# Key products between the first norm's transposes, its bias added by TensorE, and the loads in another order

### What is the reference?

```python
def _layer_norm(x, g, b):
    y = (xf - mu) * lax.rsqrt(var + LN_EPS)
    return (y * g + b)

h = _layer_norm(concatenate([meta_b, x], axis=1), ln0_g, ln0_b)     # 1040 rows of 1024
...
proj = jnp.einsum('bld,dn->bln', h, w_in)                           # k and v: 16 blocks of 128 columns
xp, qkv, z, b_logit, a_logit, gate_pool, gate_delta = jnp.split(proj, cuts, axis=-1)
qkv = jax.nn.silu(_causal_depthwise_conv(qkv.astype(f32), conv_w.astype(f32)))
beta = jax.nn.sigmoid(b_logit.astype(f32))
g = -jnp.exp(a_log.astype(f32)) * jax.nn.softplus(a_logit.astype(f32) + dt_bias.astype(f32))
o = _gated_delta_rule_chunked(padt(q), padt(k), padt(v), padt(beta), padt(g))[:, pad:]
...
h = _layer_norm(ALPHA * h + mix, ln1_g[i], ln1_b[i])                 # then the experts and a last norm
```

### Which lines change?

The column pieces become 272, 384 and 384 wide. In the norm, PE no longer waits for a bias from DVE: the transposes of four slices open an accumulation, and a product of the bias's parts (16 rows) with a mask spread over four slices of 128 columns adds to it. The spread masks come from DRAM, from a copy that the kernel makes first. Only the core's own rows still get their bias on DVE, after the last tile. ACT and DVE make the parts of the first two weight blocks in the steps of tiles 3 and 4. Behind the transposes of tiles 4 to 8, PE makes one thing each: piece 0 of block 0, the logits of piece 0, piece 0 of block 1, the logits of piece 1, piece 1 of block 0. There are four buffers for row tiles instead of three, and two PSUM buffers for transposes instead of three. The first four row tiles are asked for at once on SP's queue, the constants on ACT's queue; the masks of GpSimd that the norm doesn't need come after the first tile and after the last. The next stage makes what is left of blocks 0 and 1, and its small gate products stand one block later. `mask_spread` holds the row mask as (tile, 16, 8 x 128), written by the host.

```diff
@@ -56,7 +56,7 @@
...
-BOUNDS = (0, 348, 696, T)
+BOUNDS = (0, N_META + 2 * P, N_META + 5 * P, T)
...
@@ -178,50 +178,74 @@
...
+    EARLY = {4: (("block", 0, 0),), 5: (("logits", 0),), 6: (("block", 1, 0),), 7: (("logits", 1),), 8: (("block", 0, 1),)}
+    TAKE_ROWS = {LAG + 5: 0, LAG + 7: 1}
+    SPLIT_AT = {3: 0, 4: 1}
...
-        X = [room[0][:, u * D:(u + 1) * D] for u in range(3)]
-        H = [room[0][:, (3 + u) * D:(4 + u) * D] for u in range(2)]
+        X = [room[0][:, u * D:(u + 1) * D] for u in range(4)]
+        H = [room[0][:, (4 + u) * D:(5 + u) * D] for u in range(2)]
...
+        spread = [ph.sb(f"mask_spread{u}", [2 * DB, DB, P], F32R) for u in range(2)]
+        bias_rows, bias_lo = (room[1][0:2 * DB, 2 * D + u * P:2 * D + (u + 1) * P] for u in range(2))
+        bias_hi, bias_parts = (ph.sb(n, [2 * DB, P], F32R) for n in ("bias_hi", "bias_parts"))
...
-        TP = [ph.ps(f"t{u}", [P, DB, P]) for u in range(LAG)]
...
+        quarters = lambda t: t.rearrange("p u (b t) -> p u b t", t=P)
+        TP = [quarters(k["X"][:]), quarters(k["M"][:, PIECES - 1:PIECES + 1, :])]
+        wba, LG = ph.sb("wba", [P, DB, 16]), [kv_bank(k, 1, 1)[0:16, 0:size_of(c)] for c in range(PIECES - 1)]
+        WH, WL = k["WH"], k["WL"]
+        weights = (k["w_kv"][0][:], k["second_w_kv"])
+        gain_in, consts_in, x_in, wba_in = ph.sem("gain_in"), ph.sem("consts_in"), ph.sems("x_in", len(X)), ph.sem("wba_in")
+        copied, spread_in, rows_in = ph.sem("spread_copied"), ph.sems("spread_in", len(spread)), ph.sem("bias_rows_in")
+        sig = {n: ph.sem(n) for n in ("var", "std", "rstd", "normed", "gained", "t", "hi", "lo", "bias_hi", "bias", "h_own", "window", "ident", "ba_hi", "ba_lo", "ba_mm", "ba_rows",
+                                      "wh", "wl")}
...
-
-        logits_at = {LAG + -(-(BOUNDS[c + 1] - N_META) // P): c for c in range(PIECES - 1)}
-        LAST = max(logits_at) + 1
+        columns = lambda t, n: t[:, :, first_of(n):first_of(n) + rows_of(n)].rearrange("p (u b) t -> p u b t", u=2)
+        tiles_for = lambda c: -(-(BOUNDS[c + 1] - N_META) // P) + 1
...
         @block.sync
         def _(sp):
-            for n in range(TILES):
-                if n >= 3:
-                    sp.wait_ge(sig["normed"], n - 2)
+            def load_rows(n):
+                if n >= len(X):
+                    sp.wait_ge(sig["normed"], n - len(X) + 1)
...
-                sp.dma_start(X[n % 3][0:r, :], io["x"][t0:t0 + r, :]).then_inc(x_in[n % 3], 16)
...
+                sp.dma_start(X[n % len(X)][0:r, :], io["x"][t0:t0 + r, :]).then_inc(x_in[n % len(X)], 16)
+            def load_mask(n):
+                if n >= len(spread):
+                    sp.wait_ge(sig["t"], n - len(spread) + 1)
+                u = n % len(spread)
+                sp.dma_start(spread[u][:].bitcast(F32), io["mask_copy"][n].rearrange("k (b t) -> k b t", t=P)).then_inc(spread_in[u], 16)
+            for n in range(len(X)):
+                load_rows(n)
+            sp.wait_ge(copied, 16)
+            for n in range(len(spread)):
+                load_mask(n)
+            load_block(sp, k, io, "w_kv", 0)
+            sp.dma_start(k["second_w_kv"], io["w_kv"][1].rearrange("p (b c) -> p b c", c=P)).then_inc(k["second_in"], 16)
+            load_rows(len(X))
+            for n in range(len(X) + 1, TILES):
+                load_rows(n)
+                load_mask(n - 3)
+            for n in range(TILES - 3, TILES):
+                load_mask(n)
+            sp.wait_ge(sig["wl"], 1)
+            load_block(sp, k, io, "w_kv", 2)
...
         @block.vector
         def _(dve):
...
             def statistics(n):
-                r, x = rows_of(n), X[n % 3]
-                dve.wait_ge(x_in[n % 3], 16 * (n // 3 + 1))
+                r, x = rows_of(n), X[n % len(X)]
+                dve.wait_ge(x_in[n % len(X)], 16 * (n // len(X) + 1))
...
@@ -239,19 +263,14 @@
...
-            def add_bias(n):
...
             def lo_part(n):
-                r, cols = rows_of(n), slice(first_of(n), first_of(n) + rows_of(n))
...
-                nc.vector.tensor_tensor(k["hT_lo"][:, :, cols], TP[n % LAG][:, :, 0:r], k["hT_hi"][:, :, cols].bitcast(F32),
+                nc.vector.tensor_tensor(columns(k["hT_lo"], n), TP[n % 2][:, :, :, 0:rows_of(n)], columns(k["hT_hi"], n).bitcast(F32),
...
+            def weights_lo(u):
+                dve.wait_ge(sig["wh"], u + 1)
+                nc.vector.tensor_tensor(WL[u][:], weights[u], WH[u][:].bitcast(F32), ALU.subtract).then_inc(sig["wl"], 1)
...
             for n in range(TILES + LAG):
...
@@ -264,8 +283,13 @@
...
-                if 1 <= n <= TILES:
-                    add_bias(n - 1)
+                if n - 1 in SPLIT_AT:
+                    weights_lo(SPLIT_AT[n - 1])
+            dve.wait_ge(consts_in, 32)
+            dve.wait_ge(sig["t"], TILES)
+            nc.vector.scalar_tensor_tensor(out=k["h_own"][:], in0=bias, scalar=mask[:, TILES - 1:], in1=k["h_own"][:],
+                                           op0=ALU.mult, op1=ALU.add).then_inc(sig["h_own"], 1)
+            dve.wait_ge(sig["h_own"], 1)
...
         @block.scalar
         def _(act):
@@ -276,29 +300,42 @@
...
-                nc.scalar.activation(h_of(n)[0:r, :], X[n % 3][0:r, :], ACT.Identity, bias=shift[u][0:r], scale=rstd[u][0:r]).then_inc(sig["normed"], 1)
+                nc.scalar.activation(h_of(n)[0:r, :], X[n % len(X)][0:r, :], ACT.Identity, bias=shift[u][0:r], scale=rstd[u][0:r]).then_inc(sig["normed"], 1)
...
             def hi_part(n):
-                r, cols = rows_of(n), slice(first_of(n), first_of(n) + rows_of(n))
...
+                win = lambda first, size: k["hT_win"][:, :, first:first + size].rearrange("p (u b) t -> p u b t", u=2)
...
-                    nc.scalar.copy(k["hT_win"][:, :, 0:LEAD], TP[n % LAG][:, :, P - LEAD:P]).then_inc(sig["window"], 1)
+                    nc.scalar.copy(win(0, LEAD), TP[n % 2][:, :, :, P - LEAD:P]).then_inc(sig["window"], 1)
...
-                    nc.scalar.copy(k["hT_win"][:, :, LEAD:WIN], TP[n % LAG][:]).then_inc(sig["window"], 1)
...
+                    nc.scalar.copy(win(LEAD, OWN), TP[n % 2]).then_inc(sig["window"], 1)
+                nc.scalar.copy(columns(k["hT_hi"], n), TP[n % 2][:, :, :, 0:rows_of(n)]).then_inc(sig["hi"], 1)
+            act.dma_start(io["mask_copy"], io["mask_spread"]).then_inc(copied, 16)
+            for half in range(2):
+                act.dma_start(bias_rows[half * DB:(half + 1) * DB, :], io["ln0_b"].rearrange("(b p) -> b p", p=P)).then_inc(rows_in, 16)
+            act.dma_start(gain, row_bcast(io["ln0_g"])).then_inc(gain_in, 16)
+            act.dma_start(wba[:], io["w_ba"].rearrange("p (b c) -> p b c", c=16)).then_inc(wba_in, 16)
+            act.dma_start(mask[:], io["row_mask"]).then_inc(consts_in, 16)
+            act.dma_start(bias, row_bcast(io["ln0_b"])).then_inc(consts_in, 16)
+            act.wait_ge(rows_in, 32)
+            nc.scalar.copy(bias_hi[:], bias_rows).then_inc(sig["bias_hi"], 1)
+            for n in range(LAG + TILES):
+                if n >= LAG:
...
-                if n - 4 in logits_at:
-                    c = logits_at[n - 4]
+                if n in SPLIT_AT:
+                    u = SPLIT_AT[n]
+                    act.wait_ge((k["w_kv_in"][0], k["second_in"])[u], 16)
+                    nc.scalar.copy(WH[u][:], weights[u]).then_inc(sig["wh"], 1)
+                if n in TAKE_ROWS:
+                    c = TAKE_ROWS[n]
...
-                    nc.scalar.copy(k["ba"][:, PAD + BOUNDS[c]:PAD + BOUNDS[c + 1]], LG[c % 2][0:16, 0:size_of(c)]).then_inc(sig["ba_rows"], 1)
+                    nc.scalar.copy(k["ba"][:, PAD + BOUNDS[c]:PAD + BOUNDS[c + 1]], LG[c]).then_inc(sig["ba_rows"], 1)
...
         @block.gpsimd
@@ -306,41 +343,61 @@
...
-            masks.lower()
...
+            pool.wait_ge(sig["bias_hi"], 1)
+            masks.ch.step(nc.gpsimd.tensor_tensor(bias_lo, bias_rows, bias_hi[:].bitcast(F32), ALU.subtract))
+            masks.select(bias_rows, ALU.is_ge, 0.0, DB - 1, [[0, P]], -1)
+            masks.select(bias_lo, ALU.is_ge, 0.0, -DB, [[0, P]], 1)
+            nc.gpsimd.tensor_tensor(bias_parts[:], bias_rows, bias_lo, ALU.add).then_inc(sig["bias"], 1)
+            pool.wait_ge(gain_in, 16)
             for n in range(TILES):
...
+                if n == 0:
+                    masks.lower()
+            masks.same()
+            masks.between()
+            masks.compact()
...
         @block.tensor
         def _(pe):
+            def early(what, *which):
+                if what == "logits":
+                    c, = which
+                    pe.wait_ge(sig["lo"], tiles_for(c))
+                    pe.wait_ge(sig["ba_lo"], 1)
+                    if c:
+                        pe.wait_ge(sig["ba_rows"], c)
+                    logits(nc, k, LG[c], c).then_inc(sig["ba_mm"], 1)
+                else:
+                    u, c = which
+                    pe.wait_ge(sig["lo"], tiles_for(c))
```

(109 more changed lines are left out.)

### Where does the old version spend its time?

One profiled execution on the slowest core, in us unless ns is written; L12 is line 12 of the kernel. 1 busy time (PEld: TensorE's weight loads), 2 busy tenths in 40 slices (PEclk: granted clock), 3 DMA queues, 4 the chain that ended last, 5 costly groups with the idle time before them and its releaser, 6 DMA issues. The chain is left out here.

```text
span 987.7 us, 13513 instructions; the slowest of 8 cores (974.6 to 987.7 us)
## 1 busy us (share of the span) xinstructions
PE 800.4 (81%) x5154; PEld 575.4 (58%) x5154; DVE 573.9 (58%) x1247; ACT 259.7 (26%) x539; POOL 290.8 (29%) x290
## 2 busy tenths in 40 slices
PE   1699999999899879999989796666766676767766
PEld 1479999999899758888854592222322232223322
DVE  5935866768834446677742376464646465654444
ACT  3535243323243532223210124121212121211111
POOL 5520112200000035677700043333433323342320
PEclk9999999999988777889989799888798878787788
DMA  6262222332278611111559659999999999999995
GB/s 197 64 85 73 68 46 52 71 72 86 24 253 273 193 51 36 31 40 36 180 199 322 209 197 342 335 343 335 336 340 337 342 338 343 333 337 339 334 344 187
DMA packets 64675, 200.63 MB, mean 203 GB/s; under 512 B 31188, under 2 KB 37844, under 8 KB 46692
## 3 DMA queue, kind: packets, MB, share of 16 engines
q0 software_dynamic: 18432, 134.23, 39.8%
q1 hardware_dynamic: 37348, 63.32, 21.5%
q10 hardware_dynamic: 8832, 2.23, 1.0%
HBM read 194.21 MB, written 5.55 MB: 202 GB/s over the span
## 5 line engine op out<-in xcount | busy, mean ns | idle before, releaser
L1565 PE MATMUL peer_acc<-peer_rows,peer_diag 128*128 128x512 f32 x176 | 94.5, 698 | 37.4 <-ACT peer_diag L1605 37.4
L1565 PE MATMUL peer_acc<-kT,peer_diag 128*128 128x512 f32 x168 | 90.7, 689 | 40.9 <-ACT peer_diag L1605 40.9
L1565 PE MATMUL peer_acc<-vT,peer_diag 128*128 128x512 f32 x168 | 89.5, 681 | 34.3 <-ACT peer_diag L1605 34.1
L1565 PEld LDWEIGHTS peer_acc<-peer_rows,peer_diag 128*128 128x128 f32 x176 | 38.6, 225 | 93.1 <-issue 47.1
L1565 PEld LDWEIGHTS peer_acc<-kT,peer_diag 128*128 128x128 f32 x168 | 36.2, 223 | 94.0 <-ACT peer_diag L1605 50.8
L1565 PEld LDWEIGHTS peer_acc<-vT,peer_diag 128*128 128x128 f32 x168 | 35.9, 221 | 85.8 <-ACT peer_diag L1605 43.4
L1657 DVE SCALAR_TENSOR_TENSOR peer_rows<-peer_rows,h_own 128x1024 f32<-128x1024 f32 x44 | 53.5, 1226 | 55.1 <-DMA peer_rows<-in_peer_uv,peer_idx 55.0
L1600 ACT ACTIVATE peer_gelu<-peer_hid 128x4 f32<-128x4 f32 (+2 forms) x36 | 7.4, 206 | 284.7 <-DVE vT L1657 98.0
L1657 DVE SCALAR_TENSOR_TENSOR kT<-kT,h_own 128x1024 f32<-128x1024 f32 x42 | 51.1, 1224 | 53.1 <-DMA kT<-in_peer_uv,peer_idx 53.0
L1657 DVE SCALAR_TENSOR_TENSOR vT<-vT,h_own 128x1024 f32<-128x1024 f32 x42 | 51.1, 1226 | 51.8 <-DMA vT<-in_peer_uv,peer_idx 51.7
L539 PE MATMUL kv_m<-hT_hi,kv_wh 128*128 128x348 f32 x360 | 81.2, 333 | 0.0
(11 more groups left out here) (329 smaller groups left out, 1432.1 us busy)
## 6 DMA issues: line engine op xcount, KB each, us to landing
own_wg<-in_w_gates SPq DMA_DIRECT2D x8, 1024.0 KB, 8.1
w_kv<-in_w_kv SPq DMA_DIRECT2D x15, 512.0 KB, 4.5
w_own<-in_w_own SPq DMA_DIRECT2D x10, 512.0 KB, 5.8
own_w<-in_w_own SPq DMA_DIRECT2D x10, 512.0 KB, 5.6
kT<-in_x SPq DMA_DIRECT2D x8, 512.0 KB, 4.5
vT<-in_w_branches SPq DMA_DIRECT2D x1, 4096.0 KB, 22.2
mix_w_out<-in_w_out SPq DMA_DIRECT2D x1, 4096.0 KB, 16.2
kT<-in_w_query SPq DMA_DIRECT2D x4, 1024.0 KB, 27.0
```

The lines of the kernel that those rows point to most:

```text
L1565: last = nc.tensor.matmul(ACC[:, c, :], DIAG[s % DIAGS][:], ROWS[s % RING][:, D + c * 512:D + (c + 1) * 512], start=False, stop=s == SLOTS ...
```

### How fast was the old version?

| | us |
|---|---|
| time, median of 3 runs (lowest to highest) | 989.21 (988.93 to 993.64) |
| span of the profiled execution's slowest core (core 5) | 987.7 |
| span of the other cores | 974.6 to 983.5 |
| PE busy, of the span | 800.4 (81%) |
| DVE busy | 573.9 (58%) |
| ACT, POOL busy | 259.7, 290.8 |

### Did it help?

About level: a run takes 0.38% more time than it did.

| | before | after |
|---|---|---|
| time, median of 20 runs (us) | 990.56 | 993.62 |
| ratio of times, 95% interval | | 1.0038 (1.0022 to 1.0053) |
| span of the profiled slowest core | 987.7 | 990.5 |

The kernel is slower by 0.4%. Forecast were 982.5 us and faster. The ratio and its interval leave disturbed runs out.

A forecast was written before the change was run, and what follows sets the result against it. ScalarE and VectorE were taken to pace the first norm, and gapless TensorE the first keys-and-values blocks behind it. Saving 10, less 2 for the norm's end and 1 for gates, gives 7 us less: 982.5 us, range 978 to 987.5.

The forecast's parts named there:

- The saving: Keys-and-values stage: three of six pieces of the first two blocks, 72 TensorE products, taken out, about 10 us.
- The norm's end: First norm: ends near 57.7 us, so the next stage starts at 59 instead of 56.95 us; a price of 2 us.
- The fifth tile's transposes: First norm: they start at 31.5 instead of 33.55 us, with each row tile only about 0.6 us shorter.
- 26 us of TensorE's work: Norm from the fifth tile: transposes, bias products, 17 us of pieces or logits, and 1.8 us for starting at half rate.
- The wait for the gates: Keys-and-values stage: the gate's chain of small operations sits close before the third block, about 1 us of waiting.
- That later stages only shift: Stages behind keys-and-values: they shift with the sum of 7 us less.
- The stated way to the other side: Norm: 0.6 MB mask copy delays loads, TensorE at half rate between pieces, end 8 us or more later; about 992 us; slower 0.07.

### Why was the prediction wrong?

**The main cause.** The change takes 72 products, about 10 us, out of a stretch where TensorE has no gap, and pays 9.1 us for it at once: the keys-and-values stage starts at 65.25 instead of 56.12 us. What turns the rest into a loss is a wait in block 2: TensorE stands 6.57 us for ScalarE's exponential, which stands behind silu and so behind a convolution that the late gate products have made late, and then runs at half clock (29 matmuls in 7.57 us). With the exponentials put ahead of silu and nothing else changed, that wait was 0 and the ratio to the kernel before 0.9995 instead of 1.0038: no loss, and no gain.

**The saving, forecast as 10 us less the stretched norm.** Right in direction. With the early pieces taken out of the changed kernel alone, the ratio rose from 1.0038 to 1.0098, so they are worth about 6 us net; they lengthen the norm by 3.2 us (65.25 against 62.07).

**The norm's end, forecast 2 us later, came 9.1 us later.** This term failed.

- The fifth tile's transposes were put 2 us earlier and came 2.3 us later (34.88 instead of 32.61, medians). The forecast let each tile get about 0.6 us shorter by VectorE's 0.69 us and took the start as unchanged. From the first tile's transposes to the fifth's it took 16.2 instead of 16.9 us, so only 0.65 us went in all: where TensorE had waited 2.40 us for the bias, it now waits 1.53 us for the low part that frees a PSUM buffer, and a step takes 4.64 instead of 4.34 us. No run tried three buffers. The start came 2.9 us later. With the mask copy moved behind the gain (and the exponentials ahead of silu), the first transposes came 3.9 us earlier and the stage 2.5. The new order of loads alone (no mask copy), put into the kernel before, cost as much (first transposes 2.8 us later, stage 2.5), but by another path: GpSimd multiplied two tiles in a row, and VectorE's bias of the first tile, which the changed kernel doesn't have, took 3.35 us beside it instead of 1.27.
- From the fifth tile on the forecast had 26 us of TensorE's work and it took 29.6. A set of transposes with its bias products takes 1.62 us and not 1.43, which makes 1 us. The pieces and logits take 17.8 us at the full rate and not 17. And the first 8.3 us ran at half rate but for their last four products, where 4.6 us would have done (1.62 plus 24 products at 0.126 apart): 3.7 us and not 1.8.
- Without the early pieces the next stage still started 5.9 us later than before: 2.2 us of it were there at the fifth tile, 3.0 came between the fifth and the last tile's transposes, and 0.7 behind those. In the 3.0 lies a wait of ScalarE's, 3.96 us behind 24 logit products in a row, and the core's own rows now get their bias, 1.28 us, after the last tile. That these are the causes was read from the trace and not run.

**The wait for the gates, forecast as about 1 us before the third block.** This step failed. At that block's start the wait was only 0.38 us (for VectorE's part of the weights), but the forecast followed the chain to that point and no further. The gate products came 12 us later (74.75 instead of 62.81). VectorE had stood 6.50 us behind the gates' chain and now stood 0.15, which took up half of that; the second block's convolution still came 7 us later (97.82 instead of 90.75 in the profiled cores), while TensorE arrived about where it did before. And there was no slack: the third decay product of that block had waited already before the change, 0 to 4.73 us by core. Ten first taps instead of one in the kernel before, 7.13 us, gave the same wait and a ratio of 1.0050. An estimate from these rows puts the stage's end about 7 us later (9.1 later at its start, 10 saved, 6.6 of waiting instead of 1.5, and 29 matmuls in 7.57 us instead of 4.4 at 0.15 each); it came 8.1 later.

**That later stages only shift.** By the time of the slowest core, not so: the stage ended 8.1 us later in the changed kernel, but the time rose by 3.1 to 3.8; with the late convolution 9.2 us became 4.9, without the pieces 14.4 became 9.7. Much of that lies in which core is the slowest. In the trace before, cores 4 and 5 stand at a mean granted clock of 0.80 and 0.81 from 285 to 340 us and all four cores of their die end at 0.895 to 0.902; in the trace of the changed kernel no core is below 0.913. On the four cores of the other die, at 0.92 in both traces, the stage ended 5.8 us later and the span, by its median, 9.2 (978.7 to 987.9). Beside the experiments the median core's span went from 979.1 us before to 986.7 with the late convolution and to 991.4 without the pieces, 7.6 and 12.3 us for 9.2 and 14.4. So the stages behind do shift, to within 1.6 to 3.4 us either way, and 0.4% is what the slowest of eight cores shows of it. That TensorE gets back in clock what it stood idle for isn't shown. Why that die had the lower clock in the trace before, no run here shows either.

**The stated way to the other side** (a mask copy that delays the loads, TensorE at half rate between the pieces, 992 us) had half of the mechanism, and a time near the measured one by luck. The copy did hold back bias rows and gain, and the norm did end more than 8 us later. TensorE ran at half rate only ahead of the first piece and in it, and the loss itself came in block 2, which this rival didn't name.

### What carries over to other kernels?

Moving work off a saturated engine into an earlier stage is worth only what is left after that stage's end has moved; price the stage's start and the engine's half clock there too. When one engine's work is taken ahead, the engines that feed it keep their place: follow each later wait between them, not only the first, and read whether a small wait stands there already (here 0.88 us on the profiled core), which means that there is no slack. When two PSUM buffers take the place of three, price the wait for the freed buffer like the wait that goes. In a program order that is fixed by hand, put a short operation that frees a bank ahead of a long wait on the same engine. And when a time is that of the slowest of several cores, compare the traces core by core, at equal granted clock, before giving a difference between stages a cause.

### What did the runs show of the hardware?

- **VectorE held by GpSimd.** A one-column operation on VectorE took 1.70 us instead of 0.15 and ended with GpSimd's multiply (16.38 + 1.70 = 18.08; 15.73 + 2.33 = 18.06); a bias add of 1.27 us took 3.35 when it was issued during the second of two multiplies in a row. Low parts that read PSUM ran beside a multiply in 1.22 us. The Trainium skill, "SBUF — State Buffer", section "SBUF: two separate sides", says that a VectorE instruction with two SBUF inputs contends with a GpSimd one that reads SBUF, and the second to issue blocks until the first has finished; these rows agree.
- **Two queues, one set of DMA engines.** With row tiles on one queue and constants on another, the 512 KB gain landed 13.1 us after its issue in the changed kernel, behind a 576 KB copy (6.6 us), and 5.6 us before the change; row tiles took 7.4 us instead of 4.5. The Trainium skill, "DMA: Bandwidth & Descriptors", section "Queues, rings and completion order", has each engine go round the queues that have work; the longer landings on both queues agree with that, though four row tiles asked for at once also stand behind each other on their own queue.
- **The clock behind a wait.** After 6.57 us of standing the granted clock was 0.62 in the 7.6 us from 105.7, and one decay product took 1.41 us instead of 0.70 (the same product in the run without that wait).
